# Order of the projection tiles in a convolution and attention block: groups of four with a tail of sixteen

## The edit

The groups lose gb and put agate before ga: glu, val, agate, ga. The tail is eight gb tiles and then eight bgate tiles. The store of `acc` moves from the val tile to the agate tile, where it stands behind the store of the agate tile itself; the steps of the LayerNorm in the tail move two tiles on (`Z_LAG` 4, where the numbers were 2).

```diff
-    KINDS = ["glu", "val", "ga", "gb", "agate"]
-    TILES = [(kind, i) for i in range(H) for kind in KINDS] + [("bgate", i) for i in range(H)]
+    KINDS = ["glu", "val", "agate", "ga"]
+    TILES = [(kind, i) for i in range(H) for kind in KINDS] + [(kind, i) for kind in ("gb", "bgate") for i in range(H)]
...
+    Z_LAG = 4
...
                     if kind in OUTS:
                         store_tile(OUTS[kind][i * P:(i + 1) * P, :], outs_before(tile))
-                    ready = i if kind == "val" and i else H if tile == TAIL + 1 else 0
+                    ready = i if kind == "agate" and i else H if tile == TAIL + Z_LAG - 1 else 0
                     if ready:
                         sp.wait_ge(conv_done, ready)
                         sp.dma_start(k.conv_dram[(ready - 1) * P:ready * P, :], acc[:]).then_inc(conv_out, 16)
...
-                        if tile == TAIL + 2 and c == 0:
+                        if tile == TAIL + Z_LAG and c == 0:
                             ln_roots()
...
-                    if tile == TAIL + 1:
+                    if tile == TAIL + Z_LAG - 1:
                         ln_means()
...
-                        if n == TAIL + 1 and c == 1:
+                        if n == TAIL + Z_LAG - 1 and c == 1:
                             ln_means()
-                        if n == TAIL + 2 and c == 1:
+                        if n == TAIL + Z_LAG and c == 1:
                             ln_variances()
```

More of the change, by code:

```diff
@@ L519, in _ @@
                         tile_weights(sp, tile % 2, COLS[to] + ti * P)
-                    if tile >= TAIL + 3:
-                        for h in range(N_Z)[(tile - TAIL - 3) * Z_AT:(tile - TAIL - 2) * Z_AT]:
+                    if tile >= TAIL + Z_LAG + 1:
+                        for h in range(N_Z)[(tile - TAIL - Z_LAG - 1) * Z_AT:(tile - TAIL - Z_LAG) * Z_AT]:
                             sp.wait_ge(z_done, h + 1)
@@ L618, in silu @@
                                    bias=k.prm_t[:, R_LNB + i:R_LNB + i + 1]).then_inc(z_silu, 1)
-                silu_at = [(TAIL + 2, 3)] + [(t, c) for t in range(TAIL + 3, N_TILES) for c in range(NC_) for _ in range(2)]
+                silu_at = [(TAIL + Z_LAG, 3)] + [(t, c) for t in range(TAIL + Z_LAG + 1, N_TILES) for c in range(NC_) for _ in range(2)]
                 for tile in range(PRE, N_TILES):
@@ L692, in _ @@
                 for tile in range(PRE, N_TILES):
-                    if tile == TAIL + 2:
+                    if tile == TAIL + Z_LAG:
                         pool.wait_ge(conv_out, 16 * H)
@@ L698, in _ @@
                         pool.wait_ge(ln_sum, NC_)
-                    if tile >= TAIL + 2:
-                        for h in range(N_Z)[Z_SLOTS + (tile - TAIL - 3) * Z_AT if tile > TAIL + 2 else 0:
-                                            Z_SLOTS + (tile - TAIL - 2) * Z_AT]:
+                    if tile >= TAIL + Z_LAG:
+                        for h in range(N_Z)[Z_SLOTS + (tile - TAIL - Z_LAG - 1) * Z_AT if tile > TAIL + Z_LAG else 0:
+                                            Z_SLOTS + (tile - TAIL - Z_LAG) * Z_AT]:
                             load_z(h)
@@ L886, in ln_means @@
                     for c in range(NC_):
-                        bank_free(TAIL, c)
+                        bank_free(TAIL + Z_LAG - 2, c)
                         pe.matmul(ps[:, NC_ + c, :], k.mean_mat[:], mean[:, chunk(c)], start=True, stop=True).then_inc(ln_mm, 1)
@@ L891, in ln_variances @@
                     for c in range(NC_):
-                        bank_free(TAIL + 1, c)
+                        bank_free(TAIL + Z_LAG - 1, c)
                         pe.wait_ge(ln_sum, c + 1)
@@ L913, in tile @@
                             bank_free(n - 2, c)
-                        if n == TAIL + 2:
+                        if n == TAIL + Z_LAG:
                             pe.wait_ge(ln_mean, c + 1)
-                        if n == TAIL + 3:
+                        if n == TAIL + Z_LAG + 1:
                             pe.wait_ge(ln_root, c + 1)
```

## The program it belongs to

```python
h = rms_norm(x, norm_w) * (1 + scale) + shift              # 2048 x 1024
proj = h @ w_in                                            # 1024 -> 6720 columns
a_val, a_glu, a_gate, cq, ckv, k_pe, b_gate, g_a, g_b = split(proj)
u = a_val * sigmoid(a_glu)
u = causal_depthwise_conv(u, conv_w, conv_b)               # 31 taps along the sequence
u = silu(layer_norm(u, conv_ln_w, conv_ln_b))              # over the 1024 channels
y_a = (u * silu(a_gate)) @ w_conv_out
o = mla_attention(...)                                     # from cq, ckv, k_pe: 8 heads
y_b = (o * silu(b_gate)) @ w_attn_out
merged = sigmoid(g_a) * y_a + sigmoid(g_b) * y_b
out = rms_norm(x + gate * (merged @ w_out), final_norm_w)
```

## The kernel as it stood

| | |
|---|---|
| median of 3 runs | 2746.11 us |
| profiled execution, own time | 2742.87 us |
| its span | 2741.1 us |
| granted TensorE clock, mean | 0.981 |
| TensorE matmul (PE) busy | 2592.6 us, 95% |
| VectorE (DVE) busy | 1757.6 us, 64% |
| ScalarE (ACT) busy | 853.9 us, 31% |
| GpSimd (POOL) busy | 642.4 us, 23% |

### Profiler output for the unedited kernel

How to read it: one execution, slowest core, us unless ns; L and a number is a source line. 1 busy time by engine, 2 the same in 40 slices (tenths; PEclk the granted TensorE clock), 3 DMA queues, 4 the chain that set the end, 5 groups by cost and what they waited for, 6 DMA issues and landing times. The chain is left out here.

```text
span 2741.1 us, 32651 instructions
## 1 busy us (share of the span) xinstructions
PE 2592.6 (95%) x12185; PEld 2132.1 (78%) x12185; DVE 1757.6 (64%) x2107; ACT 853.9 (31%) x1686; POOL 642.4 (23%) x593
## 2 busy tenths in 40 slices
PE   3699999999999999999699999999999989999998
PEld 3477888888888888878578878878878768888887
DVE  5765769789798797756267677677677622132442
ACT  3432111111111111143155555555555530201221
POOL 1232211111111111133032332332332320322422
PEclk9799999999999999999899999999999999999999
DMA  7143212121221121277932122122121065666542
GB/s 263 42 151 106 64 54 77 46 77 51 67 84 46 54 83 41 69 238 268 289 103 100 44 82 105 42 78 105 47 73 69 24 222 170 192 218 210 186 157 77
DMA packets 203184, 306.74 MB, mean 112 GB/s; under 512 B 18281, under 2 KB 126893, under 8 KB 193100
## 3 DMA queue, kind: packets, MB, share of 16 engines
q1 hardware_dynamic: 196812, 284.37, 31.5%
q0 software_dynamic: 6272, 20.98, 2.5%
HBM read 202.01 MB, written 103.28 MB: 111 GB/s over the span
## 5 line engine op out<-in xcount | busy, mean ns | idle before, releaser
L52 PE MATMUL ps_proj<-h_hi,w_hi 128*128 128x512 f32 x1696 | 666.6, 393 | 13.6 <-POOL w_lo L650 11.4
L53 PE MATMUL ps_proj<-h_lo,w_hi 128*128 128x512 f32 x1696 | 661.9, 390 | 0.0
L54 PE MATMUL ps_proj<-h_hi,w_lo 128*128 128x512 f32 x1696 | 661.6, 390 | 0.0
L810 DVE SCALAR_TENSOR_TENSOR acc<-u,taps_t,acc 128x2048 f32<-128x2048 f32 x240 | 629.0, 2621 | 8.5
L52 PEld LDWEIGHTS ps_proj<-h_hi,w_hi 128*128 128x128 f32 x1696 | 319.6, 188 | 82.7 <-POOL w_lo L650 11.6
L53 PEld LDWEIGHTS ps_proj<-h_lo,w_hi 128*128 128x128 f32 x1696 | 319.8, 189 | 68.2 <-issue 2.2
L54 PEld LDWEIGHTS ps_proj<-h_hi,w_lo 128*128 128x128 f32 x1696 | 319.6, 188 | 66.7
L650 POOL TENSOR_TENSOR w_lo<-raw,w_hi 128x1024 fp32r<-128x1024 f32 x53 | 167.8, 3166 | 812.1 <-ACT w_hi L545 812.1
L1627 POOL TENSOR_SCALAR prob<-prob,rinv 128x512 f32<-128x512 f32 (+2 forms) x320 | 197.0, 636 | 355.3 <-DVE rinv L1581 355.2
L1586 DVE TENSOR_TENSOR pt_lo<-ps_t,pt_hi 128x512 fp32r<-128x512 f32 (+1 forms) x320 | 194.4, 609 | 97.9 <-ACT pt_hi L1509 93.7
L1509 ACT ACTIVATE pt_hi<-ps_t 128x512 fp32r<-128x512 f32 (+1 forms) x320 | 169.7, 532 | 239.6 <-PE ps_t L1421 239.6
(11 more groups left out here) (199 smaller groups left out, 4056.6 us busy)
## 6 DMA issues: line engine op xcount, KB each, us to landing
qlat<-qlat_dram SPq DMA_DIRECT2D x32, 1024.0 KB, 5.6
raw<-in_w_in_dram SPq DMA_DIRECT2D x52, 512.0 KB, 6.4
wada<-in_w_ada_dram SPq DMA_DIRECT2D x8, 1024.0 KB, 12.7
ga_dram<-lat SPq DMA_DIRECT2D x8, 1024.0 KB, 5.0
gb_dram<-lat SPq DMA_DIRECT2D x8, 1024.0 KB, 5.0
agate_dram<-lat SPq DMA_DIRECT2D x8, 1024.0 KB, 5.0
conv_dram<-acc SPq DMA_DIRECT2D x8, 1024.0 KB, 3.9
bgate_dram<-lat SPq DMA_DIRECT2D x8, 1024.0 KB, 5.0
```

The source lines that it names most:

```text
L52: pe.matmul(out, wh, xh, start=first, stop=False)
L53: pe.matmul(out, wh, xl, start=False, stop=False)
L54: return pe.matmul(out, wl, xh, start=False, stop=last)
L810: dve.scalar_tensor_tensor(acc[:], u[:, n:n + S], tap(n), acc[:], ALU.mult, ALU.add).then_inc(conv_tap if n < TAPS - 1 else conv_done, 1)
```

## Expected

The prediction took TensorE to bound the projection phase, with added waits for val banks: 9 + 5 x 8.3 = 50 us, plus 1 us for the stores, and nothing from the tail. It gave 2797 us, between 2780 and 2811 us.

## Measured

Change in run time: +1.9%.

The changed kernel takes 2798.86 us (median of 4 runs, 2796.90 to 2800.91) against 2746.88 us (median of 4 runs, 2741.65 to 2748.53) before: a ratio of 1.0193, with a 95% interval of 1.0175 to 1.0210. It is 52 us slower. The profiled execution took 2800.91 us, the longest of the four, and its span is 2799.1 us, 58 us more than the profiled one before.

A forecast was written before the change was run, and what follows sets the result against it.

The forecast's parts named there:

- TensorE bounds the phase and VectorE's round does not fit into a group of four: Projection phase: TensorE takes 87.0 us per group of four, VectorE's round 95.3 us, so 8.3 us are missing.
- The store behind the agate tile's own delays the second convolution by 30 us: Second group: acc leaves only behind the agate store, so the second convolution starts at about 408 us, 30 us late.
- the forecast's 377 us: Second group: the time at which VectorE would be free for its taps, before the wait for the store of acc.
- 9 us at the third group, then five times 8.3 us: Channel groups: TensorE's waits at ga for the banks of val, 50 us in sum.
- Each of the five groups behind it adds 8.3 us: Groups behind the third: VectorE's round of 95.3 us against a group of 87.0 us, 8.3 us lost in each.
- The round of 95.3 us: VectorE's work per group: 92.5 us from first tap to end of statistics, plus four products of 0.69 us with gaps.
- the sum had 1 us in all: Allowance of 1 us added in case the two stores took over 8.8 us together, costing each group a little more.
- The tail gives nothing.: Tail: no time comes back; the last tile is still followed by its read-out and store.
- the LayerNorm's statistics end 3 us before the matmuls that want them: Tail: the statistics were to be ready 3 us ahead of their matmuls.
- A time of 2745 us, if the lag never reached the banks: Rival to slower: store and taps overlap more, z stores no longer precede the last bgate stores; faster 0.03, same 0.03.
- The case in which the late store does not count: Alternative: the lag reaches the banks only at the sixth group and costs 20 us, 2766 us; no chance of its own.

## Afterwards

### Why the prediction was right, and where it was not

The forecast was 2797 us and the measured median 2798.86. The main cause is as it was named: a group of four projection tiles gives TensorE 87.0 us of work, and VectorE's round of products, 31 taps and statistics takes 91 to 93 us, so TensorE comes to wait for VectorE to free the PSUM banks of the value tile. The convolution's result, now stored 29 us later, makes it wait from the third group on and not from the seventh. In the changed kernel it waits 34.1 us for these banks in six places and restarts slowly, 43 us in all; in groups of five, which give 108.8 us, it waited for none. Of the 52 us, 29 to 32 go with the store put back at the value tile, 8.5 to 11 with bgate ahead of gb in the tail, and with these two edits undone together the group of four by itself costs 12.1 us (2756.22 against 2744.14). (The ranges are there because the changed kernel was not timed beside the others, and the kernel before took 2746.88 us beside it and 2744.1 beside them.)

Point by point:

- **TensorE bounds the phase and VectorE's round does not fit into a group of four.** Right. With three of the 31 taps left out and the store of the convolution's result back at the value tile, these waits vanish, and the kernel takes 2753.24 us.
- **The store behind the agate tile's own delays the second convolution by 30 us.** Right: by 29.3 us. VectorE would have been free 2 us later than the forecast's 377 us (at 379.3 with the store at the value tile), and the store landed when it was said to: the second convolution starts at 411.67 us in an execution whose groups began 3.1 us later than those of the kernel before, so at 408.6 against the forecast's 408. Put back at the value tile, alone, it gives 2766.98 us in place of 2798.86, so it carries 29 to 32 of the 52 us. But it is no cost by itself: the same late store in five of eight groups of five tiles takes 2743.02 us, the time of the kernel before, with 94.8 us of VectorE's waits that nobody feels. The loss comes from the two edits together: with the store at the value tile VectorE is 19 us ahead of TensorE's need at the third group and loses some 6 us of that in each, and the late store takes 29.3 at once.
- **9 us at the third group, then five times 8.3 us.** The first was 10.1 us. The step "Each of the five groups behind it adds 8.3 us" was mis-sized: a group took 93.6 us and not 95.3, so it added 6.6, 33 us for five. The round of 95.3 us was taken from a group with five weight splits of GpSimd beside it, whose 30 taps took 79.65 us; in the changed kernel three or four splits fall into a round, the 30 taps take 77.6 to 77.8 us, and the round is 91.0 or 93.1 us. Against that stands the store, for which VectorE waits 4 to 6 us in every second round, where the sum had 1 us in all. TensorE's waits alternate with it, between 8 to 11 and 1 to 2 us: a long wait puts off the next agate tile and with it the store.
- **"The tail gives nothing."** This step failed. It asked only whether the tail could give time back, and the tail costs about 10 us: with bgate ahead of gb in it, and nothing else changed, the kernel takes 2787.54 us. The first tail tiles used to be bgate, whose Silu is also the function of the convolution's output pieces, handled there. Now they are gb tiles with Sigmoid, and ScalarE loads a table of 1.28 us each time it goes from one to the other, 26 loads in all, where the other order has 10. The pieces fall behind, GpSimd's loads for them wait for their stores, and the weight split behind those loads comes late: TensorE waits 6.3 us for it. The forecast also had the LayerNorm's statistics end 3 us before the matmuls that want them; they ended 0.3 us before, and cost nothing.
- **The alternatives.** A time of 2745 us, if the lag never reached the banks, was excluded by the first wait. The case in which the late store does not count was put at 2766 us, and the kernel with the store back at the value tile took 2766.98; the agreement is luck, since the forecast had the lag reach the banks at the sixth group and 20 us of waits for them, and the trace has 7.2 us of waits from the seventh on, with 10.8 us of waits in the tail that the forecast did not have.

So the total came out within 2 us because the groups were taken 8 us too high (51 us, where they lost 43) and the tail 10 us too low. That the two misses cancel is luck.

On the table loads, the Trainium skill, ScalarE: Activation LUTs, section "What ACT_TABLE_LOAD costs", gives about 1283 ns for the load and 1380 ns for a drain with it. The traces agree with the first, 1283 ns each; in the changed kernel's timeline loads stand directly behind the instruction before them, as here, so that a switch cost 1.3 us and not 2.7:

```profile
1150.02 0.80 ACT L618 ACTIVATE acc<-acc,prm_t 128x512 f32<-128x512 f32 x1
1150.84 1.28 ACT L632 ACT_TABLE_LOAD   x1
1152.14 0.60 ACT L632 ACTIVATE lat<-ps_proj 128x512 f32<-128x512 f32 x1
```

### What to carry to other kernels

When a loop of tiles is shortened, write down the other engine's round beside the new period: an engine that was idle 13 us of 109 becomes the bound at 87, and moving work out of the loop then gains nothing, as the total for TensorE is the same. Follow also every buffer whose release hangs on a place in a queue (here one store, moved behind another tile's). It is not enough that the round is shorter than the period: the late store cost nothing in groups of 108.8 us, 12 us in groups of 87.0 with a round shortened to fit them, and 29 to 32 us with the full round. What counts is the moment of the late start plus the round, against the moment at which the bank is wanted. And see which functions ScalarE gets to alternate between after a reorder, not only which tiles.

### What was not expected of the hardware

- After four of its six waits for banks TensorE comes back at half speed. Behind the first, of 10 us, the granted clock of the changed kernel from 500.6 to 504.0 us is 0.50 (the level of 1.2 GHz), against 1.00 (2.4 GHz) in the 20 us before the wait, and the matmuls stand 0.43 us apart and not 0.23:

```profile
500.60:504.00 3.40, 3.40 (x8) 2.71 (x9) 3.33 (x5) 0.00 (x0) 0.00 (x0) 0.50 0.00 0
```

```profile
501.52 0.63 PE L54 MATMUL ps_proj<-h_hi,w_lo 128*128 128x512 f32 x1
501.95 0.63 PE L52 MATMUL ps_proj<-h_hi,w_hi 128*128 128x512 f32 x1
```

  The first fence is a row of the table by stretch (its last three numbers are granted clock, DMA share and GB/s), the second the timeline of TensorE. The granted clock is 0.50 in the same way after the waits that end at 689.47, 780.46 and 877.72 us, 16 us of work at half speed with this one and so some 8 us lost; after the wait of 1.75 us that ends at 591.51 it stays at 1.00. Of the 43 us lost in the groups 9 are not waits, and nearly all of them are here. The Trainium skill, TensorE: Matmul & The Clock Gate, section "What's actually happening", has the same two levels, and by it an engine that stood idle starts again at the lower one; the rows agree for the four waits named, of 2.34 to 10.65 us, and not for the two of 1.75 and 0.94 us.

- VectorE and GpSimd slow each other. The same instruction of VectorE on 128x2048 took 4.31 us at 493.05, while GpSimd made w_lo from 492.12 to 495.21, and 2.29 us at 583.59, with none beside it. GpSimd's own instruction took 3.09 us there, and 2.40 us at 591.41, beside the products of VectorE, which read PSUM:

```profile
493.05 4.31 DVE L825 SCALAR_TENSOR_TENSOR lat<-u,lat 128x2048 f32<-128x2048 f32 x1
...
583.59 2.29 DVE L825 SCALAR_TENSOR_TENSOR lat<-u,lat 128x2048 f32<-128x2048 f32 x1
```

```profile
492.12 3.09 POOL L651 TENSOR_TENSOR w_lo<-raw,w_hi 128x1024 fp32r<-128x1024 f32 x1 [17.91 <-ACT w_hi L546]
```

  The Trainium skill, SBUF — State Buffer, section "Who interferes with whom", says that a VectorE instruction with two SBUF inputs and a GpSimd one that reads SBUF shut each other out; the rows agree, with 2.0 us for VectorE in this meeting. From the third group on, a round took from its first tap to the end of its statistics 88.3 us in the changed kernel with three weight splits in it, 90.4 us with four, and 92.5 us before with five. That the splits are what lengthens it is read from these traces alone: no run took them away.
